# Samples' attention: the synchronisation engine issues every page transfer

**Trace summary.** One profiled execution on the slowest core, in us unless ns is written; L12 is line 12 of the kernel. 1 busy time (PEld: TensorE's weight loads), 2 busy tenths in 40 slices (PEclk: granted clock), 3 DMA queues, 4 the chain that ended last, 5 costly groups with the idle time before them and its releaser, 6 DMA issues. The chain is left out here.

```text
span 2492.0 us, 39873 instructions
## 1 busy us (share of the span) xinstructions
PE 2337.4 (94%) x15418; PEld 2164.1 (87%) x15418; DVE 1155.1 (46%) x2055; ACT 800.7 (32%) x1787; POOL 285.6 (11%) x546
## 2 busy tenths in 40 slices
PE   6998798999877999977999999999999999999999
PEld 6977798999766899844999999978999999999997
DVE  4547776313757877543323232345234434333335
ACT  5354364444435666423312121223211111111110
POOL 1004221012203422234000000000000000000000
PEclk9998699999998999988799999999999999999999
DMA  4011443321110000166111112131111111111111
GB/s 153 27 34 49 144 128 87 98 102 35 44 36 1 1 2 18 67 209 212 39 39 51 51 39 85 33 112 51 51 51 35 51 51 35 51 51 42 43 35 69
DMA packets 177129, 156.73 MB, mean 63 GB/s; under 512 B 24770, under 2 KB 158069, under 8 KB 176884
## 3 DMA queue, kind: packets, MB, share of 16 engines
q1 hardware_dynamic: 158660, 120.37, 16.4%
q0 software_dynamic: 7136, 19.07, 2.5%
q10 hardware_dynamic: 11152, 14.80, 1.7%
HBM read 142.76 MB, written 15.59 MB: 64 GB/s over the span
## 5 line engine op out<-in xcount | busy, mean ns | idle before, releaser
L181 PE MATMUL ps<-brT_r,ff_wih 128*128 128x344 f32 x1008 | 322.0, 319 | 0.0
L183 PE MATMUL ps<-brT_r,ff_wi_r 128*128 128x344 f32 x1008 | 321.6, 319 | 0.0
L182 PE MATMUL ps<-xnT_r,ff_wih 128*128 128x344 f32 x1008 | 321.3, 319 | 0.0
L3907 ACT ACTIVATE ff_sa<-ps 128x344 f32<-128x344 f32 x66 | 30.2, 458 | 563.5 <-PE ps L183 563.5
L181 PEld LDWEIGHTS ps<-brT_r,ff_wih 128*128 128x128 f32 x1008 | 189.6, 188 | 1.0
L181 PE MATMUL ps<-x_r,mg_wh 128*128 128x344 f32 x576 | 185.8, 323 | 4.6 <-DVE xnT_r L169 4.6
L183 PEld LDWEIGHTS ps<-brT_r,ff_wi_r 128*128 128x128 f32 x1008 | 189.4, 188 | 0.0
L182 PEld LDWEIGHTS ps<-xnT_r,ff_wih 128*128 128x128 f32 x1008 | 189.0, 187 | 0.4
L182 PE MATMUL ps<-xnT_r,mg_wh 128*128 128x344 f32 x576 | 185.1, 321 | 0.0
L3943 DVE TENSOR_TENSOR x<-x,ps 128x512 f32<-128x512 f32 (+1 forms) x198 | 134.9, 686 | 100.9 <-PE ps L183 100.2
L183 PE MATMUL ps<-x_r,mg_w_r 128*128 128x344 f32 x552 | 176.2, 319 | 0.0
(11 more groups left out here) (664 smaller groups left out, 5692.5 us busy)
## 6 DMA issues: line engine op xcount, KB each, us to landing
ff_wi<-in_w_ffn_in SPq DMA_DIRECT2D x42, 512.0 KB, 5.1
mg_w<-in_w_in SPq DMA_DIRECT2D x23, 512.0 KB, 4.2
ff_wo<-in_w_ffn_out SPq DMA_DIRECT2D x11, 1024.0 KB, 4.9
s_pages<-in_cache_kv_slc SPq DMA_DIRECT2D x64, 128.0 KB, 4.6
s_pages<-in_cache_kv_slc POOLq DMA_DIRECT2D x64, 128.0 KB, 3.4
sc_X<-in_cache_kv_cmp SPq DMA_DIRECT2D x56, 128.0 KB
sc_X<-in_cache_kv_cmp POOLq DMA_DIRECT2D x56, 128.0 KB, 2.4
mg_w<-in_w_branch SPq DMA_DIRECT2D x23, 256.0 KB, 4.6
```

What stands on the lines that cost most here:

```text
L181: nc.tensor.matmul(out, wh, xh, start=(first and k == 0), stop=False)
L182: nc.tensor.matmul(out, wh, xl, start=False, stop=False)
L183: ins = nc.tensor.matmul(out, wl, xh, start=False, stop=(last and k == n - 1))
L3907: nc.scalar.activation(sa[:, s % 2, :], ps[:, s % 2, 0:BLK], ACT.Silu).then_inc(silued, 1)
```

**Starting point.**

| | before |
|---|---|
| median of 3 runs | 2488.64 us (2483.34 to 2492.16) |
| profiled execution, its own time | 2493.61 us |
| its span in the trace | 2492.0 us |
| PE busy over the span | 2337.4 us (94%) |
| POOL busy over the span | 285.6 us (11%) |
| start of the page transfers to the last sample's attention | 1052.6 to 1183.2 us |

**Computes.**

```python
PAST_LEN, PAGE_SIZE, DEC_BATCH, NSA_G, HD = 2048, 128, 8, 2, 64
# page_table (DEC_BATCH, 16) int32; cache_kv_slc (N_PHYS, PAGE_SIZE, NSA_G, 2, HD) f32
phys = page_table[b_ix, start // PAGE_SIZE]
rows = (start % PAGE_SIZE)[..., None] + jnp.arange(SLC_BLOCK)
past = pool[phys[..., None], rows, g_ix[..., None]]
...
s = jnp.einsum('bqghd,bqgkd->bqghk', q, k) * (HD ** -0.5)
p = masked_softmax(s, mask[:, :, :, None, :])
return jnp.einsum('bqghk,bqgkd->bqghd', p, v)
```

**Modification.** SP issues both halves of every sample's pages. POOL no longer reads page numbers or issues page transfers; its other work stays in place. In the attending stage SP waits once per sample for the buffer, ahead of half 0, and half 1 follows.

```diff
             def _(sp):
                 sp.wait_ge(A["pt_in"], 16)
                 for b in range(2):
-                    load_kv(sp, I["cache_kv_slc"], A["pages"], A["pt"], b, 0, A["in_p"][0])
+                    for half in range(2):
+                        load_kv(sp, I["cache_kv_slc"], A["pages"], A["pt"], b, half, A["in_p"][half])
...
             def _(pool):
-                pool.wait_ge(A["pt_in"], 16)
-                for b in range(2):
-                    load_kv(pool, I["cache_kv_slc"], A["pages"], A["pt"], b, 1, A["in_p"][1])
                 pool.wait_ge(scored, 1)
                 compact_win_keys(nc.gpsimd, A["rows"][0], kw, 0, A["in_win"], A["kcomp"])
...
             def _(sp):
                 for b in range(2, B):
                     load_kv(sp, I["cache_kv_slc"], pages, pt, b, 0, in_p[0], (attended_s, b - 1))
+                    load_kv(sp, I["cache_kv_slc"], pages, pt, b, 1, in_p[1])
                 load_merge_first(M, sp)
...
                     compact_page_keys(pool, pages, ks, b, in_p, kcomp)
-                    if b + 1 < B:
-                        load_kv(pool, I["cache_kv_slc"], pages, pt, b + 1, 1, in_p[1], (attended_s, b))
```

**Forecast.** SP's serial page-number reads and issues were taken to set the pace; 13 + 20 + 3 - 1 = 35 us on 2488.6 us gave a forecast of 2523 us, with a range of 2511 to 2534 us.

**After the run.** The kernel now needs 1.5% more time.

| | before | changed |
|---|---|---|
| median | 2489.76 us (4 runs) | 2525.89 us (4 runs, 2523.97 to 2529.78) |
| ratio, 95% interval | 1 | 1.0152 (1.0134 to 1.0170) |
| span of the profiled execution | 2492.0 us | 2528.2 us |
| PE busy | 2337.4 us | 2336.5 us |
| POOL busy | 285.6 us | 251.0 us |

The changed kernel is 36 us slower. The ratio is the recorded estimate from the single runs; the two medians by themselves differ by 1.45%. PE does the same work in the same busy time; the span grew by 36.2 us of waiting.

A forecast was written before the change was run, and what follows sets the result against it.

The forecast's parts named there:

- Half a sample's pages cost SP about 9 us: Page loading on SP: eight issues take 4.2 to 5.1 us and eight serial page-number reads 4.6 us, about 9 us.
- The selecting stage ends about 13 us later: Selecting stage: SP gets two more groups, 18 us, with only 4.8 us to spare, so it ends about 13 us later.
- The 4.9 us for which PE had waited: End of selecting stage: PE's 4.9 us wait for POOL's window copy goes away, but off the path setting the end.
- In the attending stage SP no longer waits and needs 17.3 us a sample: Attending stage: SP sets the pace at about 17.3 us a sample against 13.2 us; five steps grow by 20 us.
- Sample 2's second half lands 3 us later: Attending stage, sample 2: its second half of pages lands about 3 us later, added to the sum.
- The way from the last copy to the end of the samples gets perhaps 1 us shorter: After POOL's last copy: PE needs its 13.5 us as before, perhaps a us less, counted as -1 us.
- The strongest way to the other side: SP's page loading: reads run ahead under issues, doubled work fits its waits, about 2482 us; no separate chance given.
- the best other explanation: Page transfers: a single queue moves pages more slowly than two; raised with the experiments as a rival, no chance given.

**Why the prediction was right.**

The main cause: SP (SyncE) reads a page number and issues a transfer for one page after another, 9.1 us for eight pages, and with all 16 pages of a sample on SP this is about 18.2 us, while the samples had followed one another in 13.2 us. The change took work from POOL (GpSimd), which is busy for a tenth of the time, and put it on the one engine that then set the pace. The kernel was forecast at 2523 us and took 2525.89 us, by the recorded ratio 1.52% more than before (1.34 to 1.70%).

- *Half a sample's pages cost SP about 9 us, half of that for reading page numbers.* Right. In the changed kernel twelve groups of eight issues start at 1103.98 to 1204.18 us in the attending stage, eleven steps of 9.1 us. With the page numbers fixed, so that nothing is read, and all transfers still on SP, the kernel took 2481.24 us; so the reads are what makes the difference, not the move of the transfers. (The pages then also lie side by side in memory.) The kernel before, with its pages scattered as they were and 16 idle reads more per sample on SP, took 2520.23 us, though no transfer had moved.
- *The selecting stage ends about 13 us later, since SP had only 4.8 us to spare there.* Right. POOL's first copy of the attending stage starts 13.0 us later in the trace. Of these, 1.3 us were there before the selecting stage began, and 11.7 us arose in it. The change made in the selecting stage alone cost 0.55% (0.35 to 0.74%), 9 to 18 us. PE (TensorE) had nothing to do from 1068 to 1084 us. The 4.9 us for which PE had waited for one of POOL's copies in that stage did go away, and brought nothing, as was said.
- *In the attending stage SP no longer waits and needs 17.3 us a sample, so that five steps between samples grow by 20 us.* The mechanism is right: SP waited for a buffer once, not six times. That the size fits is in part luck. From sample 2's copy to sample 7's are 87.0 us in place of 66.2 us, 20.8 us more. But 17.3 us is less than the prediction's own figures give: twice 4.2 to 5.1 us of issues and 4.6 us of reads are 17.6 to 19.4 us. SP took 18.1 us, which in five steps is 24 us more than before. The copies lie closer together, since sample 2's pages were slower to land than sample 7's (10.7 and 7.1 us from the first issue of the second half to the copy).
- *Sample 2's second half lands 3 us later.* Mis-sized: from the sample's first issue to its copy it was 20.3 us (1103.98 to 1124.28) where the kernel before had 12.7 us (1090.76 to 1103.48), 7.6 us more. In the changed kernel the second half's reads and issues stand behind the first half's issues, so the last issue ends 13.9 us after the first one began, where the two engines side by side had needed 5.1 us. With all 16 numbers read ahead of the wait for the buffer, SP alone needed 12.3 us from first issue to copy. ACT (ScalarE) had also issued 1.5 MB of other rows at 1114.4 us, and the DMA engines were busy at a share of 0.93 to 1.06 from 1116 to 1122 us; what part of the 7.6 us that makes was not tried by itself.
- *The way from the last copy to the end of the samples gets perhaps 1 us shorter.* Mis-sized the other way: to the end of the last sample's attention it was 0.5 us shorter, and to the stage's last group of matmuls, which follows it, 3.2 us. PE ran between the two at a granted clock of 0.81 (1224 to 1229.5 us), where before it was at 0.50, the lower of its two levels (1.2 GHz), from 1183 to 1191 us. That the clock is the reason is read from the traces and was not tried.

The terms as measured in the two traces are 1.3 + 11.7 + 0.2 + 7.6 + 20.8 - 3.2 = 38.4 us up to the last group of matmuls of the samples (1.3 us lie ahead of the selecting stage, 0.2 us between the first copy and sample 2's first issue); 2.2 us of this came back in later stages, and the span grew by 36.2 us. The forecast sum was 35 us. That it is so near is in part luck: sample 2 was 4.6 us too low, and the end of the stage and the later stages together gave back 4.4 us that the sum did not have.

*The strongest way to the other side was that the reads would run ahead under the issues and SP's doubled work would fit into its waits.* It did not: in the changed kernel SP's eight reads between two groups start at 1109.1 to 1112.9 us, after the last issue of one group (1108.7 us) and before the first of the next (1113.6 us). Reading all 16 numbers ahead of the wait took 2521.47 us: the way from a buffer's release matters less than the sum of SP's work.

That one queue would carry the pages more slowly than two was the best other explanation, and it fell: with nothing to read, SP alone took 2481.24 us and SP with POOL 2478.20 us (ratios to before of 0.9974 and 0.9973), and the DMA engines moved 277 and 280 GB/s in all. The Trainium skill says this in "DMA: Bandwidth & Descriptors", section "Issuing engines are not separate DMA queues": transfers of all issuing engines run on the same 16 DMA engines, so that several issuers save only the time that the sequencer needs to start them, and that time is usually small relative to the transfer. The two kernels with fixed numbers agree: SP alone issued 16 pages in 8.6 to 8.9 us, which fitted into a step of 11.75 us. What set the pace of the changed kernel is the issue together with the read in front of it, 1.1 us per page of 128 KB.

**What to carry to other kernels.**

Before moving transfers to an engine that seems idle, add up what each transfer costs on its queue, with the register reads in front of it, and compare the sum with that queue's waits in the stretch; a queue that shows no busy time can still be full. Look as well at where all engines meet: an issuing engine that was early there may become the last. To show such a cause, change the cost by itself in both directions: here idle reads added to the kernel before brought most of the loss without the change, and reads taken out of the changed kernel brought the time back.

**What the runs showed of the hardware.**

- A read of a page number keeps SP for 0.57 us (4.6 us for eight), of which the load itself is 0.27 us and the two instructions behind it 0.17 us (the rest is not accounted for). The page of the profile and its timeline show none of it; there it is seen only as holes between issues.
- With fixed numbers on both issuers the kernel before was 0.27% faster (0.13 to 0.41%), and its samples followed one another in 11.8 us on the mean rather than 13.2 us. Fixed numbers also put a sample's pages side by side in memory, so how much of this the reads had cost is not shown.
- With transfers of 128 KB issued by SP alone, the DMA engines were kept at a share of 0.83 in the attending stage, as with SP and POOL issuing; both figures include the rows that ACT has fetched.
